# Gate and up pairs: an own PSUM bank for the fourth block's ordinary products, and the product chunk turned in one piece

## The chip, the cores and the metric

The kernel runs on one core of a Trainium2 chip. The metric is the device time of one execution in microseconds (us); lower is better. The engines are named as the profile names them: PE (TensorE) with its weight loads PEld, DVE (VectorE), ACT (ScalarE), POOL (GpSimd), and SP, which issues the DMA loads.

## The reference

The kernel computes two transformer blocks for 256 tokens in float32. The change lies in the first block's feed-forward network, of which this is the core:

```python
# v: normed h, 256 x 2048; w_gate, w_up: 2048 x 5632; w_down: 5632 x 2048
h = h + (jax.nn.silu(v @ w_gate[l]) * (v @ w_up[l])) @ w_down[l]
```

## The kernel before

**Three matmuls a product.** Each float32 operand is split into a high and a low part (`whi`, `wlo` for weights, `AH`, `AL` for tokens), and every product is made by three matmuls: high by high, high by low, low by high (`three()`, lines 3117 to 3121). ACT makes the high part of a weight step (`split`, line 756), DVE the low part (`split`, line 1584). A step is 256 rows by 512 columns of a weight matrix; four step buffers form a ring.

**Pairs.** Gate and up are made in 11 chunks of 512 columns. The first is made plainly. The other ten are made as pairs: gate chunk and up chunk together, in eight groups q = 0 to 7 of 256 input rows each, and each group brings one gate step and one up step. Pair 1 stands by itself, pairs 2 to 10 are a loop. Tokens fall into two halves (0 and 1, 128 each), so a pair has four blocks of sums: gate of half 0, gate of half 1, up of half 0 and up of half 1.

**Seven products and eight products.** For q = 2, 4 and 6 (`SEVEN`) the four blocks come from seven products in the manner of Strassen and Winograd, P1 to P7, made from sums and differences of weights (`TB`, split into `TH` and `TL`) and of tokens (`XB`, split into `XH` and `XL`): 21 matmuls. For the other five q the products are ordinary, in four runs of six matmuls (`f1_eight`): run 1 adds to bank P2 (gate, half 0), run 2 to P4 (gate, half 1), run 3 to P5 (up, half 1), and run 4 adds, to P3, the up columns times the *difference* of the token halves, because up of half 0 is later made as P3 plus P5 (with what P6 and P1 give). The differences are made once, ahead of pair 1 (`f1_differences`).

**Banks.** The eight PSUM banks of a pair are P2, P4, P5, P3 (`pg` 0 to 3), a bank for transposes (`pt` 0), and P1, P6, P7 (`pt` 1 to 3).

**The tail of a pair.** When q = 6 has ended (semaphore `t_used`), `f1_out` on DVE adds the banks up: P6, then P7, then, as the runs of q = 7 end, P2, P4, P5 twice, and P3 last; two splits for the next pair stand between. ACT applies silu to the gate, DVE multiplies gate by up, and the product chunk lies in `HT`. Each add counts up the semaphore `u_sum`, eight to a pair (one of them is ACT's copy of P1). At q = 0 of the next pair, PE's four runs each wait until the bank they overwrite has been added:

```python
pe.wait_ge(u_sum, 8 * (c - 2) + (4, 5, 7, 8)[r] + d * 8)
```

**The turn.** The product chunk is transposed on PE (`f1_turn`, eight transposes) and copied to `FR` by ACT (`f1_copy`) for the down product. Before the change it goes in two pieces of four through the one bank `pt` 0: ahead of q = 2 and ahead of q = 3 of the next pair. In the last pair's case both pieces lie in the down stage, at its steps 4 and 6.

**Order.** Every engine runs its own list of instructions in the written order and waits on semaphores; nothing is reordered by a planner. The down stage that follows waits on `u_sum` at its first step, and at every second step on `f_lo`, the count of product chunks that DVE has split (`f1_lo`, line 2081).

Of the kernel before, what the change touches and what calls it, by code (L numbers as in the profile page):

```python
# [23 lines left out]
ALU = mybir.AluOpType  # L24
# [4 lines left out]
P = 128  # L29
# [44 lines left out]
SEVEN = (2, 4, 6)  # L74
EIGHT = tuple(q for q in range(8) if q not in SEVEN)
NS = len(SEVEN)
# [106 lines left out]
def two_blocks(nc, a, upto=99):  # L183
# [5 lines left out]
    with ctx:  # L189
# [135 lines left out]
        RA = at("RA", [P, KT, TOK], F32, o_f)  # L325
        NX = 2 * len(EIGHT) + 4 * NS
        XB = at("XB", [P, NX, P], F32, o_f + 16384)
# [139 lines left out]

        def x_diff(q, k):

            return 2 * EIGHT.index(q) + k  # L470

        def x_seven(q, i):

            return 2 * len(EIGHT) + 4 * SEVEN.index(q) + i

# [260 lines left out]
        def _(act):  # L736
# [388 lines left out]
            def f1_copy(c, d, r):  # L1125

                act.wait_ge(f_turned, 2 * (c - 1) + r + 1 + d * 2)
                A(FR[:, ds((d + c - 1) * 4 + 2 * r, 2), :], pt[:, 0, :].rearrange("p (c n) -> p c n", n=TOK), ACT.Copy).then_inc(f_raw, 1)

# [46 lines left out]
            def f1_pair(c, d):  # L1176

                n = F1["N"] + 16 * c
                for q in range(2, 8):
                    split(n + 2 * q, d * 16)  # L1180
                    if q in SEVEN:
                        f1_upper(n + 2 * q + 1, d * 16)
                        if q == SEVEN[1]:
                            f1_copy(c, d, 1)
                            if c == 1:
                                f1_hi(0)
                        f1_sums(q, c, d, 0)
                        f1_sums(q, c, d, 1)
                        if q == SEVEN[0]:
                            f1_copy(c, d, 0)  # L1190
                    else:
                        split(n + 2 * q + 1, d * 16)
                f1_first(c, d)
                split(n + 16, d * 16)
                split(n + 17, d * 16)
                f1_silu(c, d)
                split(n + 18, d * 16)
                split(n + 19, d * 16)
# [192 lines left out]
            if upto < 9: return  # L1391
            in2 = lambda c: lambda: prep(3, lambda k: V_GMIX + k, AH, c)
            between = {(0, 2 * g - 2): lambda g=g: f1_hi(g) for g in range(1, NFF)}
            between.update({(0, 5): lambda: f1_copy(NFF, 0, 0), (0, 7): lambda: f1_copy(NFF, 0, 1),
                            (1, 2): in2(0), (2, 2): in2(1), (3, 2): in2(2), (3, 20): root_table})
# [170 lines left out]
        def _(dve):  # L1566
# [521 lines left out]

            def f1_differences():

                for q in EIGHT:
                    x = RA[:, 2 * q:2 * q + 2, :]
                    V.tensor_tensor(XB[:, x_diff(q, 0):x_diff(q, 0) + 2, :], x[:, :, 0:P], x[:, :, P:TOK], ALU.subtract)

            def f1_seven_sums():
# [46 lines left out]
            def f1_out(c, d):  # L2142

                n = F1["N"] + 16 * c
                us, runs = 8 * (c - 1), 2 * (c - 1)
                u0, u1, g0, g1 = HT[:, 0, :], HT[:, 1, :], SG[:, 0, :], SG[:, 1, :]

                def after_u(i):
                    dve.wait_ge(u_sum, us + i + d * 8)

                dve.wait_ge(f_turned, 2 * c + d * 2)
                dve.wait_ge(t_used, 2 * NS * c + d * (2 * NS))
                after_u(1)
                V.tensor_tensor(u0, P6_, g0, ALU.add).then_inc(u_sum, 1)
                split(n + 16, d * 16)
                after_u(2)
                V.tensor_tensor(u1, P7_, u0, ALU.add).then_inc(u_sum, 1)
                split(n + 17, d * 16)
                dve.wait_ge(p_run, runs + 1 + d * 2)
                V.tensor_tensor(g0, P2_, g0, ALU.add).then_inc(u_sum, 1)  # L2160
                dve.wait_ge(step_used, n + 15 + d * 16)
                after_u(3)
                V.tensor_tensor(g1, P4_, u1, ALU.add).then_inc(u_sum, 1)
                dve.wait_ge(p_run, runs + 2 + d * 2)
                V.tensor_tensor(u0, P5_, u0, ALU.add).then_inc(u_sum, 1)
                after_u(5)
                V.tensor_tensor(u1, P5_, u1, ALU.add).then_inc(u_sum, 1)
                dve.wait_ge(step_used, n + 16 + d * 16)
                after_u(6)
                V.tensor_tensor(u0, P3_, u0, ALU.add).then_inc(u_sum, 1)  # L2170
                for t in (1, 0):
                    after_u(7 + (t == 0))
# [274 lines left out]

            ffn1({2: f1_in(3), 4: norm_ffn1, 6: lambda: rstd(2, D), 7: f1_whole, 9: f1_differences, 10: f1_seven_sums, 13: f1_combos})
            if upto < 9: return
# [163 lines left out]
        def _(pe):  # L2613
# [492 lines left out]

            def f1_turn(c, d, r):

                chunks_read(pe, F1["C"] + 2 * c + d * 2)
                if c > 1 or not isinstance(d, int) or r:  # L3110
                    pe.wait_ge(f_raw, 2 * (c - 1) + r + d * 2)
                for k in range(2):
                    for t in range(NT):
                        ins = tr(pt[:, 0, k * TOK + t * P:k * TOK + (t + 1) * P], HT[:, t, (2 * r + k) * P:(2 * r + k + 1) * P], ident)
                ins.then_inc(f_turned, 1)

# [6 lines left out]
            def tokens(kt, t):  # L3123
                return AH[:, kt, t * P:(t + 1) * P], AL[:, kt, t * P:(t + 1) * P]
# [7 lines left out]
            def f1_eight(q, c, d):  # L3132

                n = F1["N"] + 16 * c + 2 * q
                runs = ((P2_, 0, lambda k: tokens(2 * q + k, 0)), (P4_, 0, lambda k: tokens(2 * q + k, 1)),
                        (P5_, 1, lambda k: tokens(2 * q + k, 1)), (P3_, 1, lambda k: summed(x_diff(q, k))))
                for r, (o, m, x) in enumerate(runs):
                    if r in (0, 2):
                        pe.wait_ge(lo_ready, n + m + 1 + d * 16)
                    if q == 0:  # L3140
                        if c == 1:
                            pe.wait_ge(chunk_out[r % 2], F1["C"] + 1 + r // 2)
                        else:
                            pe.wait_ge(u_sum, 8 * (c - 2) + (4, 5, 7, 8)[r] + d * 8)
                    for k in range(SK):
                        ins = three(o, *x(k), *columns(n + m, k), q == 0 and k == 0, q == 7 and k == SK - 1)
                    if r in (1, 3):
                        ins.then_inc(step_used, 1)
                    elif q == 7:
                        ins.then_inc(p_run, 1)  # L3150

            def f1_seven(q, c, d):

                n = F1["N"] + 16 * c + 2 * q
                k, first, last = nth_seven(q, c), q == SEVEN[0], q == SEVEN[-1]
                pe.wait_ge(lo_ready, n + 2 + d * 16)
                three(P1_, *tokens(2 * q, 0), *columns(n, 0), first, last)
                three(P2_, *tokens(2 * q + 1, 0), *columns(n, 1), False, False).then_inc(step_used, 1)
                three(P3_, *summed(x_seven(q, 3)), *columns(n + 1, 1), False, False).then_inc(step_used, 1)
                pe.wait_ge(t_lo, 2 * k + 1 + d * (2 * NS))  # L3160
                three(P5_, *summed(x_seven(q, 0)), TH[:, 0, :], TL[:, 0, :], False, False)
                three(P7_, *summed(x_seven(q, 2)), TH[:, 1, :], TL[:, 1, :], first, last).then_inc(t_used, 1)
# [509 lines left out]
```

## Time and profile before

| | |
|---|---|
| median of 3 runs | 2411.74 us (2410.64 to 2412.1) |
| the profiled execution, its time | 2412.73 us |
| its span, first to last instruction | 2410.9 us |
| PE busy | 2401.1 us |
| DVE busy | 1653.6 us |
| ACT busy | 1324.8 us |
| one pair of the loop | 42.45 us |

The span is what the trace covers, and the execution's own time has 1.8 us around it. Busy times of different engines overlap, so they don't add up. A matmul's row gives start and duration, but matmuls overlap: the distance from start to start tells what one costs.

### The profile page before, as it was taken

Reading aid. Unit: us, or ns where it says so; the run is one execution under the profiler, and the core shown is the slowest. Engines: PE = TensorE matmul, PEld = TensorE weight load, DVE = VectorE, ACT = ScalarE, POOL = GpSimd, SP = SyncE. Lnnn points to the kernel's source line nnn. Section 1 sums busy time; section 2 is a strip of 40 time slices with the busy share of each in tenths; the row PEclk is TensorE's granted clock in tenths of the full one; section 3 lists DMA queues with packets and bytes.
Section 4 is the critical chain, followed back from the end, with each engine's and each line's share of the span. In section 5 each row is a group of like instructions: output and inputs, shape, how many; then the busy total and the mean of one; then the engine's idle time right before and its main releaser. Section 6 shows DMA issues by size and latency. Waiting matters only on the chain.

```text
span 2410.9 us, 36120 instructions
## 1 busy us (share of the span) xinstructions
PE 2401.1 (100%) x13287; PEld 2029.2 (84%) x13287; DVE 1653.6 (69%) x2053; ACT 1324.8 (55%) x1691; POOL 47.3 (2%) x105
## 2 busy tenths in 40 slices
PE   9999999999999999999999999999999999999999
PEld 8888888888888888888888888898888888888887
DVE  6578775888888875445568575477777777644465
ACT  5467754555555554445655455466656566444464
POOL 2300000000000000000000000000000000000000
PEclk9999999999999999999999999999999999999999
DMA  8654545666666666555665555665656665666664
GB/s 264 192 143 113 157 160 182 185 199 192 208 191 193 202 199 208 192 192 176 176 191 168 166 149 186 189 187 183 203 183 191 186 194 189 207 197 194 211 196 149
DMA packets 235102, 448.55 MB, mean 186 GB/s; under 512 B 14368, under 2 KB 31604, under 8 KB 234480
## 3 DMA queue, kind: packets, MB, share of 16 engines
q1 hardware_dynamic: 231712, 434.83, 58.1%
q0 software_dynamic: 3280, 12.21, 1.7%
q8 instruction: 75, 1.23, 0.2%
q14 instruction: 35, 0.29, 0.0%
HBM read 443.84 MB, written 3.15 MB: 185 GB/s over the span
## 4 chain that ended last, share of the span: by engine, by line
PE 98%; DVE 1%; ACT 1%; issue 0%; DMA 0%; SPq 0%; DVEq 0%; ACTq 0%
PE pg L2636 15%; PE pg L2638 15%; PE pg L2637 15%; PE pt L3193 7%; PE pg L3193 6%; PE pg L3119 5%; PE pg L3121 5%; PE pg L3120 5%; PE pg L3197 3%; PE pt L3197 3%; PE pg L2695 3%; PE pg L2696 3%; PE pg L2697 3%; PE pt L3119 1%; PE pt L3121 1%; PE pt L3120 1%
## 5 line engine op out<-in xcount | busy, mean ns | idle before, releaser
L1584 DVE TENSOR_TENSOR wlo<-raw,whi 128x1024 fp32r<-128x1024 f32 (+3 forms) x783 | 926.6, 1194 | 648.0 <-ACT whi L756 646.0
L756 ACT ACTIVATE whi<-raw 128x1024 fp32r<-128x1024 f32 (+3 forms) x813 | 834.4, 1033 | 861.0 <-PE pg L2638 545.2
L2636 PE MATMUL pg<-whi,FH 128*128 128x512 f32 x696 | 271.5, 390 | 0.7 <-DVE FL L2081 0.7
L2638 PE MATMUL pg<-whi,FL 128*128 128x512 f32 x696 | 270.9, 389 | 0.0
L2637 PE MATMUL pg<-wlo,FH 128*128 128x512 f32 x696 | 270.8, 389 | 0.0
L3193 PE MATMUL pt<-A,whi 128*128 128x512 f32 x704 | 244.8, 391 | 0.0
L3193 PE MATMUL pg<-A,whi 128*128 128x512 f32 x640 | 222.3, 391 | 0.0
L2636 PE MATMUL pg<-whi,A 128*128 128x512 f32 (+1 forms) x576 | 221.4, 384 | 0.0
L2638 PE MATMUL pg<-whi,A 128*128 128x512 f32 (+1 forms) x576 | 218.1, 379 | 0.0
L2637 PE MATMUL pg<-wlo,A 128*128 128x512 f32 (+1 forms) x576 | 218.0, 378 | 0.0
L3197 PE MATMUL pg<-A,wlo 128*128 128x256 f32 x704 | 197.3, 280 | 0.0
L3197 PE MATMUL pt<-A,wlo 128*128 128x256 f32 x704 | 197.1, 280 | 0.0
L3193 PEld LDWEIGHTS pt<-A,whi 128*128 128x128 f32 x704 | 131.7, 187 | 28.9
L2636 PEld LDWEIGHTS pg<-whi,FH 128*128 128x128 f32 x696 | 130.7, 188 | 28.0 <-DVE FL L2081 1.1
L2637 PEld LDWEIGHTS pg<-wlo,FH 128*128 128x128 f32 x696 | 130.7, 188 | 27.1
L2638 PEld LDWEIGHTS pg<-whi,FL 128*128 128x128 f32 x696 | 130.7, 188 | 27.0
L3193 PEld LDWEIGHTS pg<-A,whi 128*128 128x128 f32 x640 | 119.7, 187 | 26.2
L3197 PEld LDWEIGHTS pg<-A,wlo 128*128 128x128 f32 x704 | 133.2, 189 | 0.0
L3197 PEld LDWEIGHTS pt<-A,wlo 128*128 128x128 f32 x704 | 133.1, 189 | 0.0
L3119 PE MATMUL pg<-whi,A 128*128 128x512 f32 x330 | 129.5, 393 | 0.5 <-DVE HT L2074 0.5
L2695 PE MATMUL pg<-whi,A 128*128 128x512 f32 (+2 forms) x352 | 129.9, 369 | 0.0
L3121 PE MATMUL pg<-whi,A 128*128 128x512 f32 x330 | 128.6, 390 | 0.0
(602 smaller groups left out, 4077.2 us busy)
## 6 DMA issues: line engine op xcount, KB each, us to landing
raw<-w_up SPq DMA_DIRECT2D x264, 512.0 KB, 4.5
raw<-w_down SPq DMA_DIRECT2D x176, 512.0 KB, 4.4
raw<-w_in SPq DMA_DIRECT2D x151, 512.0 KB, 3.7
raw<-w_gate SPq DMA_DIRECT2D x88, 512.0 KB, 3.7
raw<-w_out SPq DMA_DIRECT2D x64, 512.0 KB, 3.7
raw<-w_ple_gate SPq DMA_DIRECT2D x32, 512.0 KB, 4.6
raw<-w_in SPq DMA_DIRECT2D x32, 388.0 KB, 3.2
raw<-w_in SPq DMA_DIRECT2D x16, 280.0 KB, 3.0
```

The source lines that it names most:

```text
L756: A(whi[:, n % RING, 0:w], raw[:, n % RING, 0:w], ACT.Copy).then_inc(hi_ready, 1)
L1584: V.tensor_tensor(wlo[:, n % RING, 0:w], raw[:, n % RING, 0:w], whi[:, n % RING, 0:w].bitcast(F32), ALU.subtract).then_inc(lo_ready, 1)
L2636: mm(o, xh, wh, start=first and k == 0, stop=False)
L2637: mm(o, xh, wl, start=False, stop=False)
L2638: ins = mm(o, xl, wh, start=False, stop=last and k == SK - 1)
L2695: mm(o, xh, wh, start=j == 0 and k == 0, stop=False)
L2696: mm(o, xh, wl, start=False, stop=False)
L3119: mm(o, xh, wh, start=first, stop=False)
L3120: mm(o, xh, wl, start=False, stop=False)
L3121: return mm(o, xl, wh, start=False, stop=last)
L3193: mm(o.rearrange("p (a n) -> p a n", a=2), wh, A2[:, :, kt, :], start=first, stop=False)
L3197: return mm(o[:, 0:TOK], wl, AH[:, kt, :], start=False, stop=last)
```

## The change

The fourth ordinary product, up of half 0, is now made directly: run 4 adds tokens of half 0, not differences, to P3. Run 3 (up, half 1) goes to a bank of its own, X22 (`pt` 0). P5 then holds products of q = 2, 4 and 6 alone, and `f1_out` adds it to both up sums ahead of P2; there is one add more, X22, and `u_sum` counts nine to a pair. The token differences go away, and with them 10 of the 22 blocks in `XB`, `XL`, `XH`. Since `pt` 0 now holds sums, the turn uses banks `pt` 1 and 2 (P1, P6) before P1 is started: all eight transposes ahead of q = 1, and q = 2 waits (`f_raw`) until ACT has copied both banks. Ahead of pair 1, the wait for the token sums moves from q = 0 to q = 2. In the down stage the turn is at step 4, whole.

```diff
-        NX = 2 * len(EIGHT) + 4 * NS
+        NX = 4 * NS
...
+        X22_ = pt[:, 0, :]
...
@@ ACT, f1_pair @@
...
-                        if q == SEVEN[1]:
-                            f1_copy(c, d, 1)
-                            if c == 1:
-                                f1_hi(0)
+                        if q == SEVEN[1] and c == 1:
+                            f1_hi(0)
                         f1_sums(q, c, d, 0)
                         f1_sums(q, c, d, 1)
                         if q == SEVEN[0]:
                             f1_copy(c, d, 0)
+                            f1_copy(c, d, 1)
...
@@ DVE, f1_out @@
                 dve.wait_ge(f_turned, 2 * c + d * 2)
                 dve.wait_ge(t_used, 2 * NS * c + d * (2 * NS))
+                chunks_read(dve, F1["C"] + 2 * c + d * 2)
                 after_u(1)
                 V.tensor_tensor(u0, P6_, g0, ALU.add).then_inc(u_sum, 1)
                 split(n + 16, d * 16)
                 after_u(2)
-                V.tensor_tensor(u1, P7_, u0, ALU.add).then_inc(u_sum, 1)
+                V.tensor_tensor(g1, P7_, u0, ALU.add).then_inc(u_sum, 1)
+                after_u(3)
+                V.tensor_tensor(u0, P5_, u0, ALU.add).then_inc(u_sum, 1)
                 split(n + 17, d * 16)
+                V.tensor_tensor(u1, P5_, g1, ALU.add).then_inc(u_sum, 1)
                 dve.wait_ge(p_run, runs + 1 + d * 2)
                 V.tensor_tensor(g0, P2_, g0, ALU.add).then_inc(u_sum, 1)
                 dve.wait_ge(step_used, n + 15 + d * 16)
-                after_u(3)
-                V.tensor_tensor(g1, P4_, u1, ALU.add).then_inc(u_sum, 1)
+                after_u(5)
+                V.tensor_tensor(g1, P4_, g1, ALU.add).then_inc(u_sum, 1)
                 dve.wait_ge(p_run, runs + 2 + d * 2)
-                V.tensor_tensor(u0, P5_, u0, ALU.add).then_inc(u_sum, 1)
-                after_u(5)
-                V.tensor_tensor(u1, P5_, u1, ALU.add).then_inc(u_sum, 1)
+                V.tensor_tensor(u1, X22_, u1, ALU.add).then_inc(u_sum, 1)
                 dve.wait_ge(step_used, n + 16 + d * 16)
-                after_u(6)
                 V.tensor_tensor(u0, P3_, u0, ALU.add).then_inc(u_sum, 1)
...
@@ PE, f1_turn, f1_eight, f1_seven, f1_pair and the down stage @@
-            def f1_turn(c, d, r):
+            def f1_turn(c, d):
                 chunks_read(pe, F1["C"] + 2 * c + d * 2)
-                if c > 1 or not isinstance(d, int) or r:
-                    pe.wait_ge(f_raw, 2 * (c - 1) + r + d * 2)
+                if c > 1:
+                    pe.wait_ge(u_sum, 9 * (c - 2) + 2 + d * 9)
...
-                        (P5_, 1, lambda k: tokens(2 * q + k, 1)), (P3_, 1, lambda k: summed(x_diff(q, k))))
+                        (X22_, 1, lambda k: tokens(2 * q + k, 1)), (P3_, 1, lambda k: tokens(2 * q + k, 0)))
...
-                            pe.wait_ge(u_sum, 8 * (c - 2) + (4, 5, 7, 8)[r] + d * 8)
+                            pe.wait_ge(u_sum, 9 * (c - 2) + 6 + r + d * 9)
...
+                if first:
+                    pe.wait_ge(f_raw, 2 * c + d * 2)
...
-                    if q == SEVEN[0]:
-                        f1_turn(c, d, 0)
-                    if q == SEVEN[0] + 1:
-                        f1_turn(c, d, 1)
+                    if q == 1:
+                        f1_turn(c, d)
...
                         if j == 0:
-                            pe.wait_ge(u_sum, 8 * (NFF - 1) - 3)
-                        if j in (4, 6):
-                            f1_turn(NFF, 0, j // 2 - 2)
+                            pe.wait_ge(u_sum, 9 * (NFF - 1) - 2)
+                        if j == 4:
+                            f1_turn(NFF, 0)
```

On DVE, the tail of a pair in the loop, before. The rows run from the add of P6 (`HT<-pt`, first row) to the add of P2 (`SG<-pg`, the row that waits for `p_run`); rows of `wlo` are the two splits, and REGISTER_ALU rows work out what is waited for.

```order
L2154 TENSOR_TENSOR HT<-pt,SG 128x512 [waits u_sum]
L1583 REGISTER_ALU
L1584 TENSOR_TENSOR wlo<-raw,whi 128x1024 [waits hi_ready]
L2149 REGISTER_ALU
L2157 TENSOR_TENSOR HT<-pt,HT 128x512 [waits u_sum]
L1583 REGISTER_ALU
L1584 TENSOR_TENSOR wlo<-raw,whi 128x1024 [waits hi_ready]
L2159 REGISTER_ALU
L2160 TENSOR_TENSOR SG<-pg,SG 128x512 [waits p_run]
```

The same place on DVE now, from the add of P6 to the add of P2:

```order
L2145 TENSOR_TENSOR HT<-pt,SG 128x512 [waits u_sum,chunk_out1,chunk_out0]
L1579 REGISTER_ALU
L1580 TENSOR_TENSOR wlo<-raw,whi 128x1024 [waits hi_ready]
L2148 TENSOR_TENSOR SG<-pt,HT 128x512 [waits u_sum]
L2139 REGISTER_ALU
L2150 TENSOR_TENSOR HT<-pg,HT 128x512 [waits u_sum]
L1579 REGISTER_ALU
L1580 TENSOR_TENSOR wlo<-raw,whi 128x1024 [waits hi_ready]
L2152 TENSOR_TENSOR HT<-pg,SG 128x512
L2153 REGISTER_ALU
L2154 TENSOR_TENSOR SG<-pg,SG 128x512 [waits p_run]
```

The two adds of P5 (lines 2150 and 2152) have moved ahead of the add of P2, and the first add waits for two counts more.

On PE, the turn before, in the loop: the end of q = 1 (up columns by token differences, `XH` and `XL`), four transposes (`pt<-C,HT`), and the start of q = 2.

```order
L3119 MATMUL pg<-whi,XH 128x512
L3120 MATMUL pg<-wlo,XH 128x512
L3121 MATMUL pg<-whi,XL 128x512
L504 ISA
L3111 REGISTER_ALU [waits chunk_out1,chunk_out0]
L3114 MATMUL pt<-C,HT 128x128 [waits f_raw]
L3114 MATMUL pt<-C,HT 128x128 x3
L3156 REGISTER_ALU
L3119 MATMUL pt<-whi,A_53 128x512 [waits lo_ready]
```

The turn now, on PE: it stands at the end of q = 0, with the start of q = 1 behind it.

```order
L3113 MATMUL pg<-whi,A_53 128x512
L501 ISA
L3102 REGISTER_ALU [waits chunk_out1,chunk_out0]
L3106 MATMUL pt<-C,HT 128x128 [waits u_sum]
L3106 MATMUL pt<-C,HT 128x128 x7
L3131 REGISTER_ALU
L3111 MATMUL pg<-whi,A_53 128x512 [waits lo_ready]
```

And the start of q = 2 on PE now, behind the last matmuls of q = 1:

```order
L3112 MATMUL pg<-wlo,A_53 128x512
L3113 MATMUL pg<-whi,A_53 128x512
L3149 REGISTER_ALU
L3150 REGISTER_ALU [waits f_raw]
L3111 MATMUL pt<-whi,A_53 128x512 [waits lo_ready]
```

The eight transposes are together and one group earlier, and the wait for ACT's copies (`f_raw`) has moved from the transposes to the first matmul of q = 2.

## Rows read from the trace of the kernel before

**Rows 1.** Page, part 1: busy time, share, instructions of each engine.

```profile
PE 2401.1 (100%) x13287; PEld 2029.2 (84%) x13287; DVE 1653.6 (69%) x2053; ACT 1324.8 (55%) x1691; POOL 47.3 (2%) x105
```

**Rows 2.** Windows, one pair: stretch, length, busy PE PEld DVE ACT POOL, clock, DMA share, GB/s.

```profile
539.09:581.54 42.45, 42.45 (x192) 35.13 (x191) 36.64 (x41) 24.08 (x28) 0.00 (x0) 1.00 0.62 198
```

**Rows 3.** Timeline, PE, end of a pair; columns: start us, us, engine, line, operation.

```profile
564.31 0.39 PE L3121 MATMUL pt<-TH,XL 128*128 128x512 f32 x1
...
575.87 0.39 PE L3121 MATMUL pg<-TH,A 128*128 128x512 f32 x1
...
576.10 0.39 PE L3119 MATMUL pg<-whi,A 128*128 128x512 f32 x1
...
581.54 0.39 PE L3119 MATMUL pg<-whi,A 128*128 128x512 f32 x1
```

**Rows 4.** Timeline, DVE, end of the same pair and head of the next.

```profile
564.84 1.23 DVE L2125 TENSOR_TENSOR TB<-raw 128x1024 f32<-128x1024 f32 x1 [1.18 <-PE pt L3121]
...
576.47 0.69 DVE L2154 TENSOR_TENSOR HT<-pt,SG 128x512 f32<-128x512 f32 x1 [2.60 <-PE pg L3121]
...
577.07 1.22 DVE L1584 TENSOR_TENSOR wlo<-raw,whi 128x1024 fp32r<-128x1024 f32 x1
...
578.21 0.68 DVE L2157 TENSOR_TENSOR HT<-pt,HT 128x512 f32<-128x512 f32 x1
...
578.81 1.22 DVE L1584 TENSOR_TENSOR wlo<-raw,whi 128x1024 fp32r<-128x1024 f32 x1
...
579.94 0.68 DVE L2160 TENSOR_TENSOR SG<-pg,SG 128x512 f32<-128x512 f32 x1
...
582.33 0.68 DVE L2170 TENSOR_TENSOR HT<-pg,HT 128x512 f32<-128x512 f32 x1
...
588.80 0.68 DVE L2131 TENSOR_TENSOR TB<-raw,TB 128x512 f32<-128x512 f32 x1
...
589.51 0.69 DVE L2133 TENSOR_TENSOR TB<-raw,TB 128x512 f32<-128x512 f32 x1
```

**Rows 5.** Timeline, ACT, end of the pair and head of the next.

```profile
580.66 1.34 ACT L1150 ACTIVATE SG<-SG,SM 128x512 f32<-128x512 f32 x2 [4.98 <-DVE SG L2160]
...
590.32 1.07 ACT L1168 ACTIVATE TH<-TB 128x1024 fp32r<-128x1024 f32 x1 [1.40 <-DVE TB L2133]
...
593.17 0.60 ACT L1128 ACTIVATE FR<-pt 128x512 f32 x1 [1.79 <-PE pt L3114]
```

**Rows 6.** Timeline, PE: around eight transposes together, and around two groups of four.

```profile
414.21 0.39 PE L2638 MATMUL pg<-whi,A 128*128 128x512 f32 x1
...
419.86 0.39 PE L2638 MATMUL pg<-whi,A 128*128 128x512 f32 x1
...
549.75 0.39 PE L3121 MATMUL pg<-whi,XL 128*128 128x512 f32 x1
...
555.21 0.60 PE L3114 MATMUL pt<-C,HT 128*128 128x128 f32 x4
...
561.14 0.39 PE L3119 MATMUL pt<-whi,A 128*128 128x512 f32 x1
```

**Rows 7.** Timeline, DVE, head of the first pair.

```profile
454.76 1.23 DVE L1584 TENSOR_TENSOR wlo<-raw,whi 128x1024 fp32r<-128x1024 f32 x1 [0.89 <-ACT whi L756]
...
455.90 1.40 DVE L2074 SCALAR_TENSOR_TENSOR HT<-pg,SM,SG 128x512 f32<-128x512 f32 x2
```

**Rows 8.** Timeline, PE, head of the first pair.

```profile
455.90 0.39 PE L3121 MATMUL pg<-whi,A 128*128 128x512 f32 x1
...
464.85 0.40 PE L3121 MATMUL pg<-whi,XL 128*128 128x512 f32 x1
```

**Rows 9.** Timeline, DVE, start of the down stage.

```profile
883.65 1.22 DVE L2081 TENSOR_TENSOR FL<-FR,FH 128x1024 fp32r<-128x1024 f32 x1
```

**Rows 10.** Timeline, PE, start of the down stage.

```profile
883.88 0.39 PE L2638 MATMUL pg<-whi,FL 128*128 128x512 f32 x1
...
890.29 0.39 PE L2638 MATMUL pg<-whi,FL 128*128 128x512 f32 x1
```

More of the change, by code:

```diff
@@ L74 @@
 SEVEN = (2, 4, 6)
-EIGHT = tuple(q for q in range(8) if q not in SEVEN)
 NS = len(SEVEN)
@@ L466, in two_blocks @@
         P1_, P6_, P7_ = (pt[:, i, :] for i in (1, 2, 3))
-        def x_diff(q, k):
-            return 2 * EIGHT.index(q) + k
+        X22_ = pt[:, 0, :]
         def x_seven(q, i):
-            return 2 * len(EIGHT) + 4 * SEVEN.index(q) + i
+            return 4 * SEVEN.index(q) + i
         def f_slot(kt):
@@ L1127, in f1_copy @@
                 act.wait_ge(f_turned, 2 * (c - 1) + r + 1 + d * 2)
-                A(FR[:, ds((d + c - 1) * 4 + 2 * r, 2), :], pt[:, 0, :].rearrange("p (c n) -> p c n", n=TOK), ACT.Copy).then_inc(f_raw, 1)
+                A(FR[:, ds((d + c - 1) * 4 + 2 * r, 2), :], pt[:, 1 + r, :].rearrange("p (c n) -> p c n", n=TOK), ACT.Copy).then_inc(f_raw, 1)
             def f1_hi(g):
@@ L1148, in f1_silu @@
                 for t in range(NT):
-                    act.wait_ge(u_sum, 8 * (c - 1) + 4 + t + d * 8)
+                    act.wait_ge(u_sum, 9 * (c - 1) + 6 + t + d * 9)
                     A(SG[:, t, :], SG[:, t, :], ACT.Silu, scale=SM[:, 4 + t:5 + t]).then_inc(chunk_out[t], 1)
@@ L1393, in _ @@
             between = {(0, 2 * g - 2): lambda g=g: f1_hi(g) for g in range(1, NFF)}
-            between.update({(0, 5): lambda: f1_copy(NFF, 0, 0), (0, 7): lambda: f1_copy(NFF, 0, 1),
+            between.update({(0, 5): lambda: [f1_copy(NFF, 0, r) for r in range(2)],
                             (1, 2): in2(0), (2, 2): in2(1), (3, 2): in2(2), (3, 20): root_table})
@@ L2087, in f1_whole @@
                 link(V.tensor_tensor(RA[:], AH.bitcast(F32), AL.bitcast(F32), ALU.add))
[L2089 to L2093, printed above, removed]
             def f1_seven_sums():
@@ L2144, in f1_out @@
                 n = F1["N"] + 16 * c
-                us, runs = 8 * (c - 1), 2 * (c - 1)
+                us, runs = 9 * (c - 1), 2 * (c - 1)
                 u0, u1, g0, g1 = HT[:, 0, :], HT[:, 1, :], SG[:, 0, :], SG[:, 1, :]
                 def after_u(i):
-                    dve.wait_ge(u_sum, us + i + d * 8)
+                    dve.wait_ge(u_sum, us + i + d * 9)
                 dve.wait_ge(f_turned, 2 * c + d * 2)
                 dve.wait_ge(t_used, 2 * NS * c + d * (2 * NS))
+                chunks_read(dve, F1["C"] + 2 * c + d * 2)
                 after_u(1)
@@ L2161, in f1_out @@
                 dve.wait_ge(step_used, n + 15 + d * 16)
-                after_u(3)
-                V.tensor_tensor(g1, P4_, u1, ALU.add).then_inc(u_sum, 1)
+                after_u(5)
+                V.tensor_tensor(g1, P4_, g1, ALU.add).then_inc(u_sum, 1)
                 dve.wait_ge(p_run, runs + 2 + d * 2)
-                V.tensor_tensor(u0, P5_, u0, ALU.add).then_inc(u_sum, 1)
-                after_u(5)
-                V.tensor_tensor(u1, P5_, u1, ALU.add).then_inc(u_sum, 1)
+                V.tensor_tensor(u1, X22_, u1, ALU.add).then_inc(u_sum, 1)
                 dve.wait_ge(step_used, n + 16 + d * 16)
-                after_u(6)
                 V.tensor_tensor(u0, P3_, u0, ALU.add).then_inc(u_sum, 1)
                 for t in (1, 0):
-                    after_u(7 + (t == 0))
+                    after_u(8 + (t == 0))
                     dve.wait_ge(chunk_out[t], F1["C"] + 2 * c + 1 + d * 2)
@@ L2446, in norm_ffn1 @@
                 squares(2, H[:, 1, :], XN[:, 1, :])
-            ffn1({2: f1_in(3), 4: norm_ffn1, 6: lambda: rstd(2, D), 7: f1_whole, 9: f1_differences, 10: f1_seven_sums, 13: f1_combos})
+            ffn1({2: f1_in(3), 4: norm_ffn1, 6: lambda: rstd(2, D), 7: f1_whole, 10: f1_seven_sums, 13: f1_combos})
             if upto < 9: return
@@ L3105, in _ @@
             F1, F2 = G["ffn1"], G["ffn2"]
-            def f1_turn(c, d, r):
+            def f1_turn(c, d):
                 chunks_read(pe, F1["C"] + 2 * c + d * 2)
-                if c > 1 or not isinstance(d, int) or r:
-                    pe.wait_ge(f_raw, 2 * (c - 1) + r + d * 2)
[L3112 to L3115, printed above, removed]
+                if c > 1:
+                    pe.wait_ge(u_sum, 9 * (c - 2) + 2 + d * 9)
+                for r in range(2):
+                    for k in range(2):
+                        for t in range(NT):
+                            ins = tr(pt[:, 1 + r, k * TOK + t * P:k * TOK + (t + 1) * P], HT[:, t, (2 * r + k) * P:(2 * r + k + 1) * P], ident)
+                    ins.then_inc(f_turned, 1)
             def three(o, xh, xl, wh, wl, first, last):
@@ L3160, in f1_seven @@
                 pe.wait_ge(t_lo, 2 * k + 1 + d * (2 * NS))
-                three(P5_, *summed(x_seven(q, 0)), TH[:, 0, :], TL[:, 0, :], False, False)
+                three(P5_, *summed(x_seven(q, 0)), TH[:, 0, :], TL[:, 0, :], first, last)
                 three(P7_, *summed(x_seven(q, 2)), TH[:, 1, :], TL[:, 1, :], first, last).then_inc(t_used, 1)
@@ L3169, in f1_pair @@
                 for q in range(8):
-                    if q == SEVEN[0]:
-                        f1_turn(c, d, 0)
-                    if q == SEVEN[0] + 1:
-                        f1_turn(c, d, 1)
+                    if q == 1:
+                        f1_turn(c, d)
+                    if q == SEVEN[0] and c == 1:
+                        pe.wait_ge(combos, 3)
                     if q in SEVEN:
@@ L3182, in ffn1 @@
                 chunk(F1, 1)
-                pe.wait_ge(combos, 3)
                 f1_pair(1, 0)
```

## The prediction, made before the run

> **What bounds the kernel now.** I read the page first: PE is busy for 2401.1 us of the 2410.9 us span [rows 1], so only two things can move the time: fewer or cheaper PE instructions, or a wait of PE. Then the windows view of one pair: 42.45 us, PE busy in all of it, the clock at 1.00, DVE busy for 36.64 us [rows 2]. Last, the timelines of PE, DVE and ACT over one pair, its tail and the next one's head: from them one reads how far ahead of PE each DVE and ACT result is. A matmul costs its distance to the next, not its 0.39 us: the 24 matmuls of q = 7 run from 576.10 to 581.54 [rows 3], so 5.44 us, 0.2267 each.
>
> The reader is to see in the DVE rows that the tail of a pair can't start early. DVE stands idle for 2.60 us until the last matmul of q = 6 (start 575.87) has ended, adds P6 at 576.47, and then works without a gap [rows 3, 4]. The add of P2 starts at 579.94 and takes 0.68, so it has ended at 580.62; PE overwrites that bank at 581.54. The room is 0.9 us.
>
> **PE's own work.** The matmuls are as many as before, 183 in a pair, of the same shape. What changes is the turn. Two groups of four transposes: from 549.75 to 561.14 there are 46 matmul distances (45 matmuls lie between), 10.43 us at 0.2267, and 11.39 went by, so two groups cost 0.96 us. Eight together: 414.21 to 419.86, with eight transposes in between, has 21 distances, 4.76 us, and 5.65 went by, so 0.89 us [rows 6]. One piece saves 0.07 us a pair, **0.7 us** in ten (bounds 0 and 1).
>
> **Work that goes away ahead of pair 1.** Five subtractions, and 10 of 22 blocks of the two splits of the sums. All of that lies behind PE: at the head of pair 1 DVE has caught up, for it waits 0.89 us on ACT's `whi` for the split at 454.76, and only then multiplies the first product chunk at 455.90 [rows 7]. ACT's part waits in turn for PE's last step. So PE's wait there (455.90 to 464.85 holds 36 distances, 8.16 us, and 8.95 went by: 0.79 us [rows 8]) stays, and I put this edit, with the later wait for the sums, at **nothing**. If that wait went away it would be -0.8 us, the lower bound.
>
> **The tail on DVE, the main term.** One add more, and two adds of P5 now stand ahead of P2's. From the add of P6, start to start: P6 to the split 0.60, the split to P7 1.14 [rows 4]. The first P5 add must wait for P7's (the third count of `u_sum`), with no split between. The nearest row for an add that waits for the one just ahead of it is `TB` at 588.80 and 589.51, 0.71 apart. Then 0.60 to the split, 1.13 to the second P5 add, 0.60 to P2's. That is 4.78 us, where 3.47 (576.47 to 579.94) are taken now.
>
> The first add also has two more waits between `t_used` and itself. From the rows: with one wait behind the count that came last, P6's add starts 0.21 us after that matmul's end (575.87 + 0.39, then 576.47); with none behind, `TB` starts 0.14 after it (564.31 + 0.39, then 564.84) [rows 3, 4]. So a wait costs up to 0.07, two cost 0 to 0.14; I take 0.07, the middle.
>
> P2's add therefore ends, counted from the start of q = 7, at 0.37 + 0.07 + 4.78 + 0.68 = 5.90 us. How long PE needs from the end of a DVE instruction to running again shows at two waits of before. At the down stage the split of `FL` ends at 884.87; 883.88 to 890.29 holds 24 distances, 5.44 us, and 6.41 went by, a loss of 0.97, so the matmul due at 884.11 came as if at 885.08: 0.21 after the split's end [rows 9, 10]. At the head of pair 1 the first multiply (half of the 1.40, with its own end, 0.74) ends at 456.64, and the matmul due at 456.13 came as if at 456.92: 0.28 [rows 7, 8]. With 0.24, run 1 of the next pair can start at 6.14, and PE is there at 5.44: **a wait of 0.70 us at the head of a pair**, at nine heads (pairs 2 to 10), 6.3 us. Bounds: 0.49 (0.60 behind P7 too, nothing for the two waits, 0.21 to PE: 0.37 + 4.67 + 0.68 + 0.21 - 5.44) and 0.81 (0.14 and 0.28). Runs 2 to 4 come 1.36 us apart on PE and their adds 0.60 apart on DVE, so they wait no more.
>
> *A rule against this term.* The row has 0.71 us for the add that waits for the add ahead, against the 0.60 between P6 and the split [rows 4]; the sum takes the row. The Trainium skill, page "VectorE: DVE Perf Modes", section "The DRAIN you can't avoid", says that a chain of instructions took as long with a semaphore after each as with one at the end, so that "the semaphore costs nothing extra here". By that the wait at a head would be 0.11 us shorter and the sum 1.0 us smaller; the trace doesn't agree where two adds of `TB` follow each other.
>
> **The head of the next pair.** All that DVE does behind the tail is later by the add of 0.60, the self-wait of 0.11 and the 0.07: 0.79 us. What is late next: ACT's two silus, which start 0.04 us behind P2's add and take 1.34 [rows 4, 5], now run from 582.04 to 583.38; the split queued behind them on ACT (about 1.07, as `TH`, which has the same size) is done at 584.45, and DVE wants it at 585.0 (P3's add now at 583.12, 0.60, and two multiplies 0.66 apart): covered by 0.6 us. `HT` itself is ready at about 585.2; PE turns it at the end of q = 0, 587.7: covered. Then the product chunk. `TB`, at 589.51 now, starts at 590.30 and ends at 590.99; ACT's `TH` follows 0.12 behind and takes 1.07, then two copies of 0.60 [rows 4, 5]: 593.38, and 0.24 to PE: 593.62. PE, after its wait, runs q = 0 from 582.24, the turn in 0.89 and q = 1, and wants P1 at 594.01. Room 0.39 us, so **nothing** is paid. Without the wait on P2 PE would be there at 593.31 and wait 0.31.
>
> **The start of the down stage.** Its first step waits for the add of P4 (0.60 behind P2's): 1.30 us by the same working. But it waits at its third step for `f_lo` anyway, which DVE now delivers 0.79 later. PE comes to it at 884.11 + 1.30 = 885.41 and finds it at 885.87, so the two waits together cost what the later one costs: **0.8 us** more than before.
>
> **The sum.** 9 x 0.70 + 0.8 - 0.7 = +6.4 us. The profiled execution took 2412.73 us (span 2410.9), 0.99 over the median of the runs; a change of the loop adds to either alike, so against the median: 2411.74 + 6.4 = **2418.1 us**, 0.27% slower. About 0.2%, 4.8 us, is what a measurement of this kernel can tell from no change.
>
> **The rivals.**
> - *The add behind P7 pays no self-wait.* The first P5 add starts 0.60 behind P7's, as P6's split does behind P6. 9 x 0.59 + 0.7 - 0.7 = +5.3 us, 2417.0. Against it stands the 0.71 of the two `TB` rows. It is what the rule of the Trainium skill above would give.
> - *ACT's copies are late as well.* The room of 0.39 us holds only if the copies follow `TH` without a gap, and in the rows a copy has always had 1.79 us of idle time ahead of it [rows 5], so the trace can't show that. If they come 0.7 us later, PE waits 0.3 at q = 2 of nine pairs: +2.8, so +9.2 us, 2420.9.
> - *No wait at the head: not slower.* P2's add would have to end 0.70 us sooner, which is one add with its distance: if the second P5 add ran beside the split, say, run 1 would find its bank free. Then ACT's copies decide, since PE comes to q = 2 sooner: 0.31 us at nine pairs, 2.8, so 2.8 + 0.8 - 0.7 = +2.9 us, 2414.6, no measurable change. For it speaks that DVE instructions start before the last has ended (0.60 apart, 0.68 long); but the 4.78 counts that already.
> - *A gain on PE.* No wait at heads or copies, the turn at its bound of -1.0 us, and the wait of 0.8 at pair 1 gone: 2410.0. Both waits would have to be absent, and the rows of DVE speak against the first.
>
> **Chances and range.** Forecast 0.66, with its own range of 2415.7 to 2420.0 (0.49 to 0.81 at nine heads, 0.6 to 1.0 at the down stage, 0 to 1.0 for the turn). No self-wait 0.12, late copies 0.10, no head wait 0.10, gain on PE 0.02. The range of 2415.0 to 2420.3 leaves out the gain, the case without a head wait for the most part, and half of the late copies. Slower by over 0.2% (above 2416.6): nine tenths of the forecast, two thirds of the case without a self-wait, all late copies: 0.78. Within 0.2%: 0.19. Faster: 0.03.
>
> **What would show it.** Right: at each head of pairs 2 to 10 a PE wait whose releaser is the DVE add of P2 (`SG<-pg`), a pair of 43.0 to 43.1 us, none at q = 2, a longer wait at the first step of the down stage and a shorter one at the third, and eight transposes at 0.89 us. Wrong: the add of P2 ending before q = 7 has run, or waits whose releaser is ACT's copy to `FR`.

## The result and the profile after

The changed kernel took 2418.56 us (median of 9 runs, 2417.14 to 2419.77) where the kernel before took 2411.62 beside it: ratio 1.0028, 95% interval 1.0018 to 1.0038. It is slower, and by the amount forecast (2418.1, range 2415.0 to 2420.3). The profiled execution took 2417.79 us.

The page after, beside [rows 1]: PE is as busy as before, and 5.1 us more span has gone by.

```profile
span 2416.0 us, 36079 instructions
...
PE 2401.6 (99%) x13287; PEld 2027.3 (84%) x13287; DVE 1658.6 (69%) x2058; ACT 1324.7 (55%) x1691; POOL 47.2 (2%) x105
```

So PE has new waits. The view of PE's waits after (waiting tile, line and releaser: us in total, times, longest) names them:

```profile
PE pg L3111 <- DVE SG L2154: 3.3, 9, 0.4
PE pt L3250 <- DMA H<-x: 2.0, 1, 2.0
...
PE pg L2627 <- DVE SG L2157: 1.0, 1, 1.0
PE pt L3111 <- DVE HT L2070: 0.5, 1, 0.5
...
PE pg L2627 <- DVE FL L2077: 0.2, 1, 0.2
```

Nine waits on the add of P2 (line 2154), one on the add of P4 (line 2157), and the shorter one on `FL`. This view counts only the time in which PE was idle, and so gives too little: 0.39 us at a head of pairs 3 to 10, 0.19 at that of pair 2. What a head costs is read from the timeline of PE and the distances, 0.2267 each:

```profile
581.13 0.39 PE L3113 MATMUL pg<-whi,A 128*128 128x512 f32 x1
581.91 0.50 PE L3111 MATMUL pg<-whi,A 128*128 128x512 f32 x1 [0.39 <-DVE SG L2154]
582.25 0.39 PE L3112 MATMUL pg<-wlo,A 128*128 128x512 f32 x1
...
587.26 0.39 PE L3113 MATMUL pg<-whi,A 128*128 128x512 f32 x1
587.49 1.03 PE L3106 MATMUL pt<-C,HT 128*128 128x128 f32 x8
588.28 0.48 PE L3111 MATMUL pg<-whi,A 128*128 128x512 f32 x1
```

581.13 to 587.26 holds 24 distances, 5.44 us, and 6.13 went by: 0.69 us lost. 0.55 of it is the late start, 0.11 the longer distance to the second matmul (581.91 to 582.25), and the rest lies in the next few. The windows view (its columns are those of [rows 2]) has the pair at 43.08 us at a granted clock of 1.00, where [rows 2] have 42.45:

```profile
587.49:630.57 43.08, 42.69 (x193) 35.10 (x192) 37.46 (x42) 24.19 (x27) 0.00 (x0) 1.00 0.61 195
```

The tail on DVE that makes the wait, beside [rows 4]:

```profile
576.38 0.69 DVE L2145 TENSOR_TENSOR HT<-pt,SG 128x512 f32<-128x512 f32 x1 [2.69 <-PE pg L3113]
576.99 1.22 DVE L1580 TENSOR_TENSOR wlo<-raw,whi 128x1024 fp32r<-128x1024 f32 x1
578.12 0.68 DVE L2148 TENSOR_TENSOR SG<-pt,HT 128x512 f32<-128x512 f32 x1
578.84 0.69 DVE L2150 TENSOR_TENSOR HT<-pg,HT 128x512 f32<-128x512 f32 x1
579.44 1.22 DVE L1580 TENSOR_TENSOR wlo<-raw,whi 128x1024 fp32r<-128x1024 f32 x1
580.58 0.68 DVE L2152 TENSOR_TENSOR HT<-pg,SG 128x512 f32<-128x512 f32 x1
581.17 0.68 DVE L2154 TENSOR_TENSOR SG<-pg,SG 128x512 f32<-128x512 f32 x1
```

P6 to P2 is 4.79 us. The add of P5 starts 0.72 behind that of P7, for whose count it waits; P6's split and P2's add, which wait for no DVE instruction, start 0.61 and 0.59 behind theirs. P2's add ends at 581.85, and PE's next matmul starts 0.06 us later.

ACT's copies and the first matmul of q = 2 (timelines of ACT and of PE): the copies end at 592.99, PE comes at 593.82 and doesn't wait.

```profile
591.92 1.07 ACT L1125 ACTIVATE FR<-pt 128x512 f32 x2
```

```profile
593.59 0.39 PE L3113 MATMUL pg<-whi,A 128*128 128x512 f32 x1
593.82 0.39 PE L3111 MATMUL pt<-whi,A 128*128 128x512 f32 x1
```

The start of the down stage on PE, beside [rows 10]: 1.38 us between two matmuls at the first step, 0.58 at the third.

```profile
882.69 0.39 PE L3113 MATMUL pg<-whi,A 128*128 128x512 f32 x1
884.07 0.50 PE L2627 MATMUL pg<-whi,FH 128*128 128x512 f32 x1 [0.99 <-DVE SG L2157]
...
889.41 0.39 PE L2629 MATMUL pg<-whi,FL 128*128 128x512 f32 x1
889.99 0.50 PE L2627 MATMUL pg<-whi,FH 128*128 128x512 f32 x1 [0.19 <-DVE FL L2077]
```

**A start that scatters.** The profiled spans differ by 5.1 us, the medians by 6.9. A part of that lies in the first 20 us: PE's second group of eight transposes, which no edit touches, starts at another time in each execution. From the timelines of PE, first before, then after:

```profile
20.29 1.04 PE L2707 MATMUL pt<-C,H 128*128 128x128 f32 x8
```

```profile
19.07 1.04 PE L2698 MATMUL pt<-C,H 128*128 128x128 f32 x8
```

Two things move it here. PE has waited for the first loads (`H<-x`) until 8.48 us before and until 8.12 after. Behind it some matmuls come 0.43 us apart, about twice the usual distance: eight distances before (9.82 to 13.22), three after (9.46 to 10.74). After, the windows view gives a granted clock of 0.50 from 8 to 10 us, which is 1.2 GHz, behind a wait of 2.02 us; before, it gives 1.00 there, so for that kernel a low clock is not shown.

From that second group to the end it is 2410.9 - 20.29 = 2390.6 us before and 2416.0 - 19.07 = 2396.9 after: +6.3. This *rest of the span* is given for every run below, with the mean period of the pairs. The runs of a kernel also lie in two bunches some 1.7 us apart (of the 11 runs of e7_no_wait_pair1, eight lie at 2410.22 to 2410.85, three at 2412.10 to 2413.15), so medians can differ by that much for no reason that an edit gives.

| kernel | median us (runs) | ratio to before, 95% interval | rest of the span | pair |
|---|---|---|---|---|
| before | 2411.62 (9), 2411.11 (27), 2410.88 (28) | | 2390.6 | 42.45 |
| changed | 2418.56 (9) | 1.0028 (1.0018 to 1.0038) | 2396.9 | 43.08 |
| e1_gates_first | 2414.70 (11) | 1.0010 (1.0001 to 1.0019) | 2392.7 | 42.55 |
| e2_copies_apart | 2411.73 (11) | 1.0001 (0.9992 to 1.0010) | 2391.3 | 42.39 |
| e3_split_between | 2416.16 (11) | 1.0020 (1.0011 to 1.0029) | 2395.6 | 42.95 |
| e4_one_add_more | 2424.28 (5) | 1.0050 (1.0036 to 1.0063) | 2403.0 | 43.69 |
| e5_differences_back | 2419.10 (7) | 1.0031 (1.0020 to 1.0042) | 2397.2 | 43.12 |
| e6_turn_in_two | 2417.64 (8) | 1.0026 (1.0016 to 1.0036) | 2397.4 | 43.13 |
| e7_no_wait_pair1 | 2410.74 (11) | 1.0000 (0.9991 to 1.0009) | 2390.6 | 42.39 |
| e8_first_sums_early | 2409.42 (11) | 0.9990 (0.9981 to 0.9999) | 2388.2 | 42.39 |

The three medians of before belong to the run of the changed kernel, to e1 to e4, and to e5 to e8.

### The profile page after: what moved, and what is told of

It is laid out like the page before. It is cut to its first block, busy times and chain, and to the rows that moved or that the text cites. A ratio compares the mean times of both kernels' runs of the same rounds, so it can differ in the third digit from the quotient of the medians.

```text
span 2416.0 us, 36079 instructions
## 1 busy us (share of the span) xinstructions
PE 2401.6 (99%) x13287; PEld 2027.3 (84%) x13287; DVE 1658.6 (69%) x2058; ACT 1324.7 (55%) x1691; POOL 47.2 (2%) x105
## 4 chain that ended last, share of the span: by engine, by line
PE 95%; DVE 2%; issue 1%; ACT 1%; DMA 0%; SPq 0%; DVEq 0%; ACTq 0%
PE pg L2627 15%; PE pg L2629 15%; PE pg L2628 15%; PE pt L3186 7%; PE pg L3186 6%; PE pg L3190 3%; PE pt L3190 3%; PE pg L3111 3%; PE pg L3113 3%; PE pg L3112 3%; PE pg L2686 3%; PE pg L2687 3%; PE pg L2688 3%; PE pt L3111 2%; PE pt L3113 2%; PE pt L3112 2%
```

## The experiments

The theory: the tail on DVE, longer ahead of P2's add, makes PE wait at the head of each pair. The rivals to test: that the add behind P7 pays nothing for its wait, that ACT's copies matter, and that the removed differences or the turn do.

### e1_gates_first: P2 and P4 added before P5

```diff
-V.tensor_tensor(u0, P5_, u0, ALU.add).then_inc(u_sum, 1)
 split(n + 17, d * 16)
-V.tensor_tensor(u1, P5_, g1, ALU.add).then_inc(u_sum, 1)
 dve.wait_ge(p_run, runs + 1 + d * 2)
 V.tensor_tensor(g0, P2_, g0, ALU.add).then_inc(u_sum, 1)
...
+V.tensor_tensor(g1, P4_, u1, ALU.add).then_inc(u_sum, 1)
+V.tensor_tensor(u0, P5_, u0, ALU.add).then_inc(u_sum, 1)
...
+V.tensor_tensor(u1, P5_, u1, ALU.add).then_inc(u_sum, 1)
```

P7's sum goes to `u1`, and the waits on `u_sum` are numbered to suit.

> The changed kernel with the adds of P2 and P4 put back ahead of the two adds of P5 (silu and PE's waits on u_sum to match); bank X22, the turn in one piece and the adds' number stay. Theory (the loss is the wait of run 1 for P2's add): the waits at the nine heads are gone, about 9 x 0.69 = 6.2 us; left are the later f_lo at the down stage (+0.8), the turn (-0.7), and at q = 2 a wait for ACT's copies of 0.1 (by the rows of the changed kernel: copies end 592.99, + 0.24, PE due 0.69 sooner than 593.82) to 0.3 us in nine pairs: 2412.6 us, 2411.7 to 2414.5. Rival (the loss comes from the turn, the copies or the new bank, not from the order of the adds): stays at 2417 to 2419.

The waits at the heads are gone; the pair fell from 43.08 to 42.55, the rest of the span by 4.2 us. That settles where the main loss is. It is still 2.1 us over the kernel before, and the median of 2414.70 lies above the expected 2412.6 and just outside the expected range. Of the 2.1, 0.4 is a wait on ACT in a later stage (`pt` on `DG`, 0.3 us in the view of waits), which e1, e2 and e7 show and the other runs don't: from the down stage's turn to the end it is 1520.8 us in these three and 1520.3 to 1520.5 in the rest of the kernels with the change. Its cause is open. At q = 2 of pairs 3 to 10 the timeline of PE shows a loss that the view of waits doesn't list, since PE was never idle:

```profile
591.06 0.39 PE L3114 MATMUL pg<-whi,A 128*128 128x512 f32 x1
591.34 0.49 PE L3112 MATMUL pt<-whi,A 128*128 128x512 f32 x1
591.67 0.40 PE L3113 MATMUL pt<-wlo,A 128*128 128x512 f32 x1
```

This is pair 4. Two distances of 0.28 and 0.33 are 0.16 too long, at eight pairs 1.3 us. Its releaser is ACT's second copy, here in the timeline of ACT, which ends at 591.21 when the matmul is due at 591.29:

```profile
590.14 1.07 ACT L1125 ACTIVATE FR<-pt 128x512 f32 x2
```

A result 0.08 us ahead of its time is too late by 0.16: the 0.24 us from another engine to PE again.

### e2_copies_apart: q = 2 waits for the first copy only

```diff
-                    pe.wait_ge(f_raw, 2 * c + d * 2)
+                    pe.wait_ge(f_raw, 2 * c - 1 + d * 2)
...
+                if first:
+                    pe.wait_ge(f_raw, 2 * c + d * 2)
                 three(P6_, *summed(x_seven(q, 1)), TH[:, 2, :], TL[:, 2, :], first, last)
```

This is put on e1_gates_first.

> As the run before, and q = 2 waits only for the first copy ahead of P1 and for the second ahead of P6, six products later. Theory: if ACT's copies hold PE at q = 2 there, 0.1 to 0.3 us in nine pairs, this takes all of it away, since the first copy ends 0.5 us earlier: 2411.7 us, and no PE wait at q = 2. Rival (no wait for copies is left once P2's add is early): same time as the run before.

As expected: the pair is 42.39, no wait is left in the loop, and the time is that of the kernel before. The pair is 0.06 shorter than before, but the down stage waits more: 1.63 us beyond the usual distance at its third step, where the kernel before has 0.81. PE comes there as soon as before, but the split of `FL` ends 12.53 us behind the start of q = 7 and not 11.64. The timeline of PE:

```profile
881.27 0.39 PE L2630 MATMUL pg<-whi,FL 128*128 128x512 f32 x1
883.13 0.50 PE L2628 MATMUL pg<-whi,FH 128*128 128x512 f32 x1 [1.48 <-DVE FL L2077]
```

### e3_split_between: the add of P5 no longer right behind that of P7

```diff
 V.tensor_tensor(g1, P7_, u0, ALU.add).then_inc(u_sum, 1)
+split(n + 17, d * 16)
 after_u(3)
 V.tensor_tensor(u0, P5_, u0, ALU.add).then_inc(u_sum, 1)
-split(n + 17, d * 16)
 V.tensor_tensor(u1, P5_, g1, ALU.add).then_inc(u_sum, 1)
```

> The changed kernel with the second split put between the add of P7 and the first add of P5, so that no add waits for the one just ahead of it before P2's; the number of instructions ahead of P2's add is the same. Theory (an add that waits for the add ahead of it starts 0.71 us behind it, not 0.60): the head wait falls from 0.69 to 0.58 us, 1.0 us over nine heads and 0.1 at the down stage: 2417.5 us, and P6's add to P2's 4.68 us instead of 4.79. Rival (the semaphore costs nothing, the self-wait is hidden): 2418.6 us and 4.79 us.

The instructions are the same, in another order, and the chain from P6 to P2 is 4.67 us instead of 4.79; the timeline of DVE:

```profile
574.71 0.69 DVE L2145 TENSOR_TENSOR HT<-pt,SG 128x512 f32<-128x512 f32 x1 [2.70 <-PE pg L3113]
...
576.45 0.68 DVE L2148 TENSOR_TENSOR SG<-pt,HT 128x512 f32<-128x512 f32 x1
577.05 1.21 DVE L1580 TENSOR_TENSOR wlo<-raw,whi 128x1024 fp32r<-128x1024 f32 x1
578.18 0.68 DVE L2151 TENSOR_TENSOR HT<-pg,HT 128x512 f32<-128x512 f32 x1
...
579.38 0.68 DVE L2154 TENSOR_TENSOR SG<-pg,SG 128x512 f32<-128x512 f32 x1
```

The pair fell by 0.13 and the rest of the span by 1.3 us, near the 1.1 expected; the median fell by 2.4, to 2416.16 where 2417.5 was expected, and what goes beyond the 1.3 isn't explained. The loss at a head of pairs 3 to 10 fell from 0.69 to 0.56. So the wait for the add just ahead is paid for at each head, and the rival without it (2417.0) was wrong by that.

### e4_one_add_more: one add more in the tail

```diff
 V.tensor_tensor(u1, P5_, g1, ALU.add).then_inc(u_sum, 1)
+V.tensor_tensor(UC[:, 0:2, :].rearrange("p a n -> p (a n)"), P5_, g0, ALU.add)
 dve.wait_ge(p_run, runs + 1 + d * 2)
 V.tensor_tensor(g0, P2_, g0, ALU.add).then_inc(u_sum, 1)
```

The added result is not used.

> The changed kernel with one more add of 128x512 from PSUM on DVE, into a tile that nothing reads, just ahead of P2's add. Theory (DVE's chain up to P2's add sets the head of each pair, with nothing to spare): every head waits 0.60 us longer, 9 x 0.60 = 5.4, and the down stage 0.6: 2424.5 us. Rival (part of the head wait is slack that other waits of PE take up, or PE is held by something else): less than half of that, below 2421.5 us.

Each 0.60 us added to the chain comes out whole at the head of the next pair: 43.69 - 43.08 = 0.61, and the rest of the span grew by 6.1 us. The median of 2424.28 is the 2424.5 expected.

### e5_differences_back and e6_turn_in_two

```diff
-        NX = 4 * NS
+        NX = 2 * len(EIGHT) + 4 * NS
...
+            def f1_differences():
...
+                    V.tensor_tensor(XB[:, i:i + 2, :], x[:, :, 0:P], x[:, :, P:TOK], ALU.subtract)
```

> The changed kernel with the five subtractions put back ahead of pair 1 and the blocks of the split sums back to 22 of 12 (their results are not read by any matmul). This puts 3.1 us of work back on DVE and 1.1 on ACT. Theory: all of it lies behind PE, no change: 2418.5 us (2417.5 to 2419.5), pair 43.09, and the wait at the head of pair 1 as long as without them (0.67 beyond the usual distance). Rival: the removed work was on the path that ends pair 1's wait; then this wait grows by up to 3 us and the time to 2421.

No change, as expected: PE's wait at the head of pair 1 is 0.50 us in the trace (0.51 without the work). The pair differs by 0.04, though its instructions on PE are the same: so much two traces can differ, here at the heads (0.73 lost, not 0.69).

```diff
+                    if q == 1 and r == 1:
+                        f1_turn(c, d, (1,))
...
-                        f1_turn(c, d)
+                        f1_turn(c, d, (0,))
```

> The changed kernel with the turn of the product chunk in two pieces of four transposes again: one ahead of q = 1, the other behind the first run of q = 1. Theory (the prediction's term): two groups cost 0.96 us where one costs 0.89, so the pair goes from 43.09 to 43.16 and the time to 2419.2 us (2418.2 to 2420.2); q = 2 does not wait, for the copies still come behind TH on ACT. Rival: a group costs nothing of its own, only its transposes; then the pair stays at 43.09 and the time at 2418.5.

The times don't decide it: the median of 2417.64 is below both the expected 2419.2 and the rival's 2418.5, and the pair is 0.05 longer than that of the changed kernel, but 0.01 longer than that of e5_differences_back. Read at the groups (timeline of PE), a group of four takes 0.36 and 0.35 to the next matmul, and that one 0.31 and 0.32 to its next: without one distance each, 0.44 and 0.44, together 0.88. Eight together (587.49, 588.28 and 588.60 of the changed kernel) take 1.11 less one distance, 0.88 too. What a second group costs lies in the few matmuls behind it. It shows over the whole stretch from the last matmul of q = 0 to the first of q = 2, which holds 25 distances, 5.67 us: here 588.14 to 594.75, so 0.94 us for the turn, and 0.93 or 0.94 at all nine pairs. With the turn in one piece (587.26 to 593.82 in the changed kernel) it is 0.89 and 0.92 by turns, as in e5 and e2, 0.91 in the mean. Two pieces cost 0.03 us more here, less than half of the 0.07 expected. The rows of two pieces:

```profile
588.14 0.39 PE L3114 MATMUL pg<-whi,A 128*128 128x512 f32 x1
588.37 0.60 PE L3107 MATMUL pt<-C,HT 128*128 128x128 f32 x4
588.73 0.48 PE L3112 MATMUL pg<-whi,A 128*128 128x512 f32 x1
589.04 0.40 PE L3113 MATMUL pg<-wlo,A 128*128 128x512 f32 x1
...
590.20 0.60 PE L3107 MATMUL pt<-C,HT 128*128 128x128 f32 x4
590.55 0.48 PE L3112 MATMUL pg<-whi,A 128*128 128x512 f32 x1
590.87 0.39 PE L3113 MATMUL pg<-wlo,A 128*128 128x512 f32 x1
...
594.75 0.39 PE L3112 MATMUL pt<-whi,A 128*128 128x512 f32 x1
```

### e7_no_wait_pair1 and e8_first_sums_early: what is left

In e2_copies_apart two waits stand in the stages that the change touches: at the head of pair 1 and at the third down step.

```diff
                         if c == 1:
-                            pe.wait_ge(chunk_out[r % 2], F1["C"] + 1 + r // 2)
+                            if r != 2:
+                                pe.wait_ge(chunk_out[r % 2], F1["C"] + 1 + r // 2)
```

> The kernel with gate sums first and copies waited for apart (2411.73 us), and run 3 of pair 1 no longer waits for the first product chunk, since its new bank (X22) holds nothing of it; run 4 still waits for the second half. Theory: DVE ends the second half 0.66 us behind the first and PE comes to run 4 1.36 us after run 3, so the wait of pair 1 goes altogether: -0.67, 2411.1 us (2410.3 to 2412.0). Rival: the wait only moves to run 4, 2411.7, since all of pair 1's head hangs on when DVE gets ACT's split.

Expected 2411.1, measured 2410.74; the rest of the span fell by 0.7. Pair 1 has no wait, neither at run 3 nor at run 4: the change gave run 3 a bank of its own, and this wait could have gone with it.

```diff
-            return (kt + FKT - 4) % FKT
+            return 4 * {0: 10, 1: 7, 2: 8, 3: 9}.get(kt // 4, kt // 4 - 4) + kt % 4
...
+                if isinstance(d, int) and d == NFF - 3:
+                    f1_lo(1)
                 f1_out(c, d)
```

ACT's `f1_hi(1)` stands in q = 5 of pair 10 likewise, and the loops of ACT and DVE are one pair shorter, with pair 10 written out behind them.

> The kernel before this one, and the split of the second product chunk (FH, FL) for the down stage is made in pair 10, before its gate sums, not at the down stage's start: the blocks no longer used by the differences give three chunks of FH a place of their own, and pair 10 is written out on ACT and DVE so that the split stands in it. Theory: the wait of 1.63 us beyond the usual distance at the third down step goes, and the next split is in time: 2409.5 us (2408.5 to 2410.5), faster than before by 0.08%. Rival 1: the wait moves to the fourth or fifth step, since DVE's splits of the weights and of FL come as late as before: 2410.3 to 2411. Rival 2: the pair that is written out stops an engine while its code is loaded: 2411 or more, with a gap on DVE or ACT at the start of pair 10.

The split of `FL` now falls into the idle time of DVE ahead of P6's add (timeline of DVE), and PE passes the third down step without a gap, at 882.21 (timeline of PE):

```profile
869.07 1.22 DVE L2080 TENSOR_TENSOR FL<-FR,FH 128x1024 fp32r<-128x1024 f32 x1
871.59 0.69 DVE L2148 TENSOR_TENSOR HT<-pt,SG 128x512 f32<-128x512 f32 x1 [1.30 <-issue]
```

```profile
881.99 0.39 PE L2636 MATMUL pg<-whi,FL 128*128 128x512 f32 x1
882.21 0.39 PE L2634 MATMUL pg<-whi,FH 128*128 128x512 f32 x1
```

2409.42 us against 2410.88 for the kernel before: 0.06% faster, as expected (2409.5). The interval just leaves out no change, but the difference is smaller than the scatter of the runs (2410.44 to 2413.34 for the kernel before) and than the 0.2% that the prediction holds to be measurable. What is shown is the wait that is gone: the rest of the span fell by 2.4 us against e7, 0.4 of it the wait on `DG`, which this run doesn't have. From pair 10's turn to that of the down stage 47.81 us go by, 49.67 in e7_no_wait_pair1. Neither rival shows: no later step waits, and there is no gap at the start of pair 10.

## Why the prediction was right

- **The bound.** PE's waits were the thing to count: its busy time differs by 0.5 us, the rest of the span by 6.3.
- **The head wait, +6.3.** Forecast 0.70 at nine heads, measured 0.69 at eight and 0.50 at that of pair 2: 6.0 us. The chain was 4.79 (4.78 forecast), its start 0.46 behind that of q = 7 (0.44), so the value taken for the two waits was about right. From the end of P2's add PE needed 0.20 us (6.13 less 0.46, 4.79 and 0.68) where 0.24 was taken, and the chain came 0.03 later than forecast, so that these two slips nearly cancel by luck. The step that was off is that nine heads were counted as equal. For the head of pair 2 the chain starts earlier, P6's add at 490.19, 0.26 behind q = 7 at 489.93, and the wait is shorter by as much. That chain is the tail of pair 1, which is written out, while the tails of pairs 2 to 10 stand in a loop, where REGISTER_ALU instructions first work out what is waited for. In e8, where pair 10 is written out too, its chain starts 0.26 behind q = 7 as well (the add at 871.59, in a row of e8, and q = 7 at 871.33), and 0.45 behind it in the loop of that run. The kernel before already had 0.25 at pair 1 and 0.37 in the loop, so this could have been read from its trace. With the two waits more, the start came 0.09 later in the loop and 0.01 later at pair 1. That the register instructions cost this is likely, but was not tested by itself. The rows are from the timelines of PE (first matmul of q = 7) and DVE (add of P6): the changed kernel in the loop, the same at pair 1, the kernel before at pair 1, and e8 at pair 10.

```profile
575.92 0.39 PE L3111 MATMUL pg<-whi,A 128*128 128x512 f32 x1
```

```profile
489.93 0.39 PE L3111 MATMUL pg<-whi,A 128*128 128x512 f32 x1
490.19 0.69 DVE L2145 TENSOR_TENSOR HT<-pt,SG 128x512 f32<-128x512 f32 x1 [2.44 <-PE pg L3113]
```

```profile
491.21 0.39 PE L3119 MATMUL pg<-whi,A 128*128 128x512 f32 x1
491.46 0.69 DVE L2154 TENSOR_TENSOR HT<-pt,SG 128x512 f32<-128x512 f32 x1 [2.44 <-PE pg L3121]
```

```profile
871.33 0.39 PE L3118 MATMUL pg<-whi,A 128*128 128x512 f32 x1
```

- **What sets the head.** e1 and e4 show that this chain and nothing else sets the head; e3 shows its term of 0.12 for the add that waits.
- **The rule that was weighed.** The Trainium skill, "VectorE: DVE Perf Modes", "The DRAIN you can't avoid", tells of a chain of eight copies that took as long with a semaphore after each as with one at the end: "the semaphore costs nothing extra here". For the adds of this case the trace doesn't agree: they start 0.60 us apart though each is 0.68 long, a wait for the instruction just ahead costs 0.12 us (0.72 against 0.60, start to start), and to put other work between took it away (e3).
- **ACT's copies, nothing.** Right, with more room than the forecast 0.39: the copies, back to back, took 1.07 us and not twice 0.60, so they end 0.83 ahead of PE, 0.59 with the 0.24. That without the head wait the copies would decide, the rival's 0.31 us at each pair, was right in kind (up to 0.16 in e1, at eight pairs).
- **The down stage, +0.8.** Measured: distances of 1.38 and 0.58 with 0.11 behind each, less two of 0.2267, are 1.26 + 0.46 = 1.72, where before had 0.81 + 0.11 = 0.92. That is +0.8.
- **The turn, -0.7.** By the pairs without waits (42.39 against 42.45) it is 0.06 a pair, 0.6 in ten; two pieces at the places of e6 bring back 0.03 of it. The sign holds in both; the size may depend on where the pieces stand.
- **The differences, nothing.** Right (e5): pair 1's wait is as long with them as without.

Together 6.0 + 0.8 - 0.6 = 6.2, and the rest of the span grew by 6.3. The median grew by 6.9; the 0.6 more is less than the scatter of the runs, and no row shows what it is.

## What to carry to other kernels

Where PE is busy all the time, cost a change by the chain that frees each bank: from the last matmul of one stage, over the adds in their written order, to the first matmul that overwrites it. An add that nobody waits for yet belongs behind those that free banks (e1), and a wait for two results ahead of the use of one is worth splitting (e2). Once the loop has no wait left, look at its ends: here 2.6 us lay in one wait for a bank that had changed (0.7, e7) and one split that idle time could take (1.9, e8).

## What the runs showed of the hardware

- PE starts 0.06 us behind the end of the DVE add that it waits for, but then runs its first distance at 0.34 us instead of 0.2267. What a wait costs is so 0.14 us more than the late start, and a release 0.08 us ahead of time still costs 0.16 (e1).
- A loss of 0.16 us in a pair can stand in no view of waits: only distances between matmuls show it.
- A DVE add that waits for the add just ahead starts 0.72 us behind it, where one that doesn't starts 0.59 to 0.61 behind (e3 takes the difference away).
- The first DVE add of the tail, which waits for PE, starts 0.46 us behind the start of PE's next products in a loop and 0.26 behind it in a pair that is written out (the changed kernel and e8).
- PE's second group of eight transposes started between 17.62 us (e3_split_between) and 20.29 (before): first loads and matmuls that came 0.43 us apart behind them moved it, by which profiled spans of two kernels can differ for no reason of their own.
